# Last expert pair loaded in finer pieces, output stored by quarters, and the gate/up products of every pair reordered

## The edit

In the last pair alone ("b" of the last body): gate/up chunks 6 and 7 hold row block 6 of both experts and row block 7 of both, in place of two blocks of one expert each (`load_step`); TensorE waits for each just before its block. Down chunks 10 and 11 come as four quarters of 1 MB, one row block of both experts each (`load_halves`), and the products go row block by row block in place of column half by column half (`last_quarters`). In the other pairs, row blocks 6 and 7 are both finished for banks 0 and 2 before banks 1 and 3 are taken. The output is stored in four quarters, each as soon as its own add is done, without the drain and the flag of VectorE.

```diff
@@ -441,7 +441,7 @@
         mask_ready = sem("mask_ready")
         flag_ready = sem("flag_ready")
         stored = sem("stored")
-        out_ready = sem("out_ready")
+        half_landed = [sem(f"half_landed{i}") for i in range(2)]
 
         weights_used = sem("weights_used")
         gate_up_done = sem("gate_up_done")
@@ -592,6 +592,15 @@
                     m = max(m for m in range(BODY_CHUNKS) if SLOT_OF[m] == SLOT_OF[n])
                     wait_used(i - 1, m // PAIR_CHUNKS, m % PAIR_CHUNKS)
 
+            def load_halves(c, j):
+
+                e0 = j * 4 + 2
+                dst = moe_slot(1, c).rearrange("p (k e m) -> p k e m", k=2, e=2)
+                for kk in range(2):
+                    row = (4 + 2 * (c - 10) + kk) * P
+                    src = a["w_down"][0, bass.ds(e0, 2), row:row + P, :].rearrange("e p m -> p e m")
+                    sp.dma_start(dst[:, kk, :, :], src).then_inc(moe_chunk_landed(1, c) if kk else half_landed[c - 10], 16)
+
             def load_moe(b, c, j):
 
                 e0 = j * 4 + 2 * b
@@ -606,13 +615,25 @@
                         .rearrange("e (p k) m -> p (e k m)", k=4)
                 sp.dma_start(moe_slot(b, c), src).then_inc(moe_chunk_landed(b, c), 16)
 
-            def load(i, j, n):
+            def load_step(c, j):
+
+                src = a["w_gu"][0, bass.ds(j * 4 + 2, 2), 6 * P:8 * P, :]\
+                    .rearrange("e (p k) m -> p e k m", k=2)[:, :, c - 6, :]
+                sp.dma_start(moe_slot(1, c).rearrange("p (e m) -> p e m", e=2), src)\
+                    .then_inc(moe_chunk_landed(1, c), 16)
+
+            def load(i, j, n, last=False):
                 wait_slot(i, n)
-                load_moe(n // PAIR_CHUNKS, n % PAIR_CHUNKS, j)
+                if last and n >= BODY_CHUNKS - 2:
+                    load_halves(n % PAIR_CHUNKS, j)
+                elif last and n in (PAIR_CHUNKS + 6, PAIR_CHUNKS + 7):
+                    load_step(n % PAIR_CHUNKS, j)
+                else:
+                    load_moe(n // PAIR_CHUNKS, n % PAIR_CHUNKS, j)
 
             def body(i, j, last):
                 for n in range(MOE_SLOTS, BODY_CHUNKS):
-                    load(i, j, n)
+                    load(i, j, n, last)
                 if not last:
                     for n in range(MOE_SLOTS):
                         load(i + 1, j + 1, n)
@@ -644,12 +665,14 @@
             with sp.If(over > SLOTS):
                 with sp.Fori(1, PASSES) as p:
                     one_pass(p)
-
-
-            sp.wait_ge(out_ready, 1)
-            for t in range(TT):
-                sp.dma_start(out[0, t * P:(t + 1) * P, :], x[:, t, :]).then_inc(stored, 16)
-            sp.wait_ge(stored, 16 * TT)
+                sp.wait_ge(misc_out["dve"], MISC_COUNT["dve"] * (PASSES * BODIES + 1))
+
+
+            for n in range(4):
+                sp.wait_ge(misc_out["dve"], MISC_COUNT["dve"] * BODIES + MISC_ORD[f"add_b{n}"])
+                t, r = n % 2, slice(n // 2 * W, (n // 2 + 1) * W)
+                sp.dma_start(out[0, t * P:(t + 1) * P, r], x[:, t, r]).then_inc(stored, 16)
+            sp.wait_ge(stored, 16 * 4)
 
 
         @block.gpsimd
@@ -1111,7 +1134,7 @@
                 end(pe.matmul(b[:, 0:TT * EXPERTS], ones[:, :], mask.rearrange("p t e -> p (t e)"),
                               start=True, stop=True))
 
-            def gate_up(i, b, p):
+            def gate_up(i, b, p, last=False):
 
 
                 s = "ab"[b]
@@ -1119,6 +1142,20 @@
                     pe.wait_ge(member_ready, (i + p) * 2 + 2)
                 for g in range(2):
                     gather(i, s, b, g)
+
+                def products(k, n, w):
+                    for e in range(2):
+                        r = slice(e * SLOTS, (e + 1) * SLOTS)
+                        ins = pe.matmul(bank[n][r, :], xT[:, k, r], w[e][:, n * 512:(n + 1) * 512],
+                                        start=False, stop=k == KT - 1, skip_group_check=True)
+                        if n == 3 and by_step and k == 6 and e == 1:
+                            ins.then_inc(weights_used, 1)
+                        elif n == 3 and k % 2 and (e == 0 or k < KT - 1) and not (by_step and k == 7):
+                            ins.then_inc(weights_used, 1)
+                    if k == KT - 1 and n in (2, 3):
+                        ins.then_inc(gate_up_done, 1)
+
+                by_step = last and b == 1
                 for k in range(KT):
                     if k % 4 == 0:
                         wait_misc_out(pe, i, f"gather_{s}{k // 4}")
@@ -1126,20 +1163,25 @@
                         scatter(i, "a", 0, (1, 3, 4, 5).index(k))
                     if k == 6:
                         turn(i, f"turn_{s}", b, p)
+                    if by_step and k >= 6:
+                        wait_moe_chunk(pe, i, b, k)
+                        w = [moe_slot(b, k)[:, e * 2 * FF:(e + 1) * 2 * FF] for e in range(2)]
+                        for n in (0, 2, 1, 3):
+                            products(k, n, w)
+                        continue
                     if k % 2 == 0:
                         wait_moe_chunk(pe, i, b, k)
                         wait_moe_chunk(pe, i, b, k + 1)
-                    w = [moe_slot(b, k // 2 * 2 + e)[:, k % 2 * 2 * FF:(k % 2 + 1) * 2 * FF] for e in range(2)]
-                    for n in (0, 2, 1, 3):
-                        for e in range(2):
-                            r = slice(e * SLOTS, (e + 1) * SLOTS)
-                            ins = pe.matmul(bank[n][r, :], xT[:, k, r],
-                                            w[e][:, n * 512:(n + 1) * 512],
-                                            start=False, stop=k == KT - 1, skip_group_check=True)
-                            if k % 2 and n == 3 and (e == 0 or k < KT - 1):
-                                ins.then_inc(weights_used, 1)
-                        if k == KT - 1 and n in (2, 3):
-                            ins.then_inc(gate_up_done, 1)
+                        w = [[moe_slot(b, k // 2 * 2 + e)[:, kk * 2 * FF:(kk + 1) * 2 * FF] for e in range(2)]
+                             for kk in range(2)]
+                    if k < 6:
+                        for n in (0, 2, 1, 3):
+                            products(k, n, w[k % 2])
+                    elif k == 7:
+                        for pair in ((0, 2), (1, 3)):
+                            for kk in (6, 7):
+                                for n in pair:
+                                    products(kk, n, w[kk % 2])
 
             def turn(i, name, b, p):
 
@@ -1151,13 +1193,16 @@
                                        ident[:, :])
                 misc_end(ins)
 
-            def hidden_turn(i, name, b, half):
+            def hidden_turn(i, name, b, half, blocks=False):
                 o = open_misc(pe, i, name)
                 pe.wait_ge(hid_ready, i * 4 + 2 * b + half + 1)
                 for m in range(4):
 
                     c = 4 * P * half + m
-                    ins = pe.transpose(o[:, m * P:(m + 1) * P], hid[:, c:c + 4 * P - 3:4], ident[:, :])
+                    rows = hid[:, c:c + 4 * P - 3:4]
+                    if blocks:
+                        rows = hid[:, (4 * half + m) * P:(4 * half + m + 1) * P]
+                    ins = pe.transpose(o[:, m * P:(m + 1) * P], rows, ident[:, :])
                 misc_end(ins)
 
             def down_bias(i, b):
@@ -1167,9 +1212,31 @@
                     pe.matmul(bank[4 + n][:, :], select_rows(b, n), bias_down[32 * n:32 * n + 32, :],
                               start=True, stop=False, skip_group_check=True)
 
-            def down(i, b, s):
+            def last_quarters(i, p):
+
+                wait_misc_out(pe, i, "hidT_b1")
+                for kk in range(4):
+                    if kk % 2:
+                        wait_moe_chunk(pe, i, 1, 10 + kk // 2)
+                    else:
+                        pe.wait_ge(half_landed[kk // 2], p * 16 + 16)
+                    w = moe_slot(1, 10 + kk // 2).rearrange("p (k e m) -> p k e m", k=2, e=2)[:, kk % 2, :, :]
+                    for n in range(2):
+                        for e in range(2):
+                            r = slice(e * SLOTS, (e + 1) * SLOTS)
+                            ins = pe.matmul(bank[4 + n][r, :], hidT[:, 4 + kk, r], w[:, e, n * 512:(n + 1) * 512],
+                                            start=False, stop=kk == 3, skip_group_check=True)
+                        if kk == 3:
+                            ins.then_inc(y_done, 1)
+                    if kk == 1:
+                        ins.then_inc(weights_used, 1)
+
+            def down(i, b, s, p, last):
 
                 for half in range(2):
+                    if half and b and last:
+                        last_quarters(i, p)
+                        return
                     for e in range(2):
                         wait_moe_chunk(pe, i, b, 8 + 2 * half + e)
                     wait_misc_out(pe, i, f"hidT_{s}{half}")
@@ -1187,7 +1254,7 @@
```

(10 more changed lines are left out.)

## What the kernel has to compute

```
t = h.reshape(256, 1024)
logits = t @ w_r + b_r                      # 32 experts
top_v, top_i = top_k(logits, 4);  top_w = softmax(top_v)
comb = one_hot(top_i, 32) weighted by top_w, summed        # (256, 32)
for e in range(32):
    gu = t @ w_gu[e] + b_gu[e]              # 1024 x 2048 weights
    g, u = split(gu);  g = min(g, 7);  u = clip(u, -7, 7)
    hdn = (u + 1) * (g * sigmoid(1.702 * g))
    y = hdn @ w_dn[e] + b_dn[e]             # 1024 x 1024 weights
    acc += comb[:, e] * y
out = x + g2 * acc
```

## Where the time went without the edit

| | |
|---|---|
| measured time, median | 1296.98 us |
| the profiled execution's own time | 1298.09 us |
| span of its trace | 1296.3 us |
| PE busy | 1221.3 us, 94% |
| DVE busy | 408.7 us, 32% |
| ACT busy | 172.2 us, 13% |
| bytes moved, mean rate | 475.73 MB, 367 GB/s |
| chain that ended last | PE 68%, DMA 23%, DVE 4%, ACT 2% |

### Profiler output for the unedited kernel

The page is one execution under the profiler, slowest core; times in us unless marked ns, Lnnn a source line. Parts: engine busy times, 40 slices in busy tenths (PEclk is TensorE's granted clock), DMA queues, the critical chain, the costliest instruction groups (busy, mean ns, idle before and its releaser), DMA issues.

```text
span 1296.3 us, 13989 instructions
## 1 busy us (share of the span) xinstructions
PE 1221.3 (94%) x5550; PEld 579.1 (45%) x5550; DVE 408.7 (32%) x774; ACT 172.2 (13%) x311; POOL 33.0 (3%) x50
## 2 busy tenths in 40 slices
PE   5999999999999999999999998989999998989996
PEld 1777478887543243334334333433333332333432
DVE  5178895884422211120221102120311211120212
ACT  3222004231221010010101001000100010010100
POOL 3300100001000000000000000000000000000000
PEclk9999999999999999999999999999999999999998
DMA  9943442879499999999999999999999999999994
GB/s 375 383 168 116 145 164 98 312 286 399 164 374 424 388 428 429 429 429 429 429 429 428 429 428 429 428 429 429 429 428 429 429 429 429 428 429 428 427 427 174
DMA packets 49362, 475.73 MB, mean 367 GB/s; under 512 B 3905, under 2 KB 4065, under 8 KB 22706
## 3 DMA queue, kind: packets, MB, share of 16 engines
q1 hardware_dynamic: 48082, 471.26, 87.3%
q0 software_dynamic: 1248, 4.03, 0.9%
HBM read 474.22 MB, written 1.05 MB: 367 GB/s over the span
## 4 chain that ended last, share of the span: by engine, by line
PE 68%; DMA 23%; DVE 4%; ACT 2%; issue 1%; SPq 0%; ACTq 0%; DVEq 0%
PE bank L1136 21%; PE bank L1182 15%; DMA ring_sb<-w_down 13%; PE bank L836 10%; DMA ring_sb<-w_gu 9%; PE bank L1081 4%; PE bank L997 3%; PE bank L1198 3%; PE bank L845 3%; PE bank L1026 2%; PE bank L1095 1%; DVE area_sb L2056 1%; DVE area_sb L1800 1%; ACT area_sb L1442 1%; PE bank L761 1%
## 5 line engine op out<-in xcount | busy, mean ns | idle before, releaser
L1136 PE MATMUL bank<-ring_sb,area_sb 128*64 128x512 f32 x1536 | 400.2, 598 | 13.9 <-DMA ring_sb<-w_gu 13.9
L1136 PEld LDWEIGHTS bank<-ring_sb,area_sb 128*64 128x64 f32 x1536 | 124.9, 137 | 223.0 <-issue 213.2
L1182 PE MATMUL bank<-ring_sb,area_sb 128*64 128x512 f32 x640 | 175.5, 603 | 8.2 <-DMA ring_sb<-w_down 8.2
L1136 PE MATMUL bank<-area_sb 128*64 128x512 f32 x512 | 171.2, 594 | 0.0
L836 PE MATMUL bank<-area_3h_sb,ring_sb 128*128 128x256 f32 x704 | 154.2, 379 | 0.0
L836 PEld LDWEIGHTS bank<-area_3h_sb,ring_sb 128*128 128x128 f32 x704 | 133.2, 190 | 20.1 <-issue 1.8
L2056 DVE TENSOR_SCALAR area_sb<-bank 128x512 f32<-128x512 f32 x32 | 22.0, 688 | 319.1 <-PE bank L1136 319.1
L2080 DVE TENSOR_TENSOR area_sb<-area_sb,bank 128x512 f32<-128x512 f32 x64 | 44.0, 688 | 211.8 <-PE bank L1198 211.8
L2087 DVE TENSOR_TENSOR area_sb<-bank,area_sb 128x512 f32<-128x512 f32 x32 | 22.1, 692 | 220.1 <-PE bank L1182 220.1
L1182 PEld LDWEIGHTS bank<-ring_sb,area_sb 128*64 128x64 f32 x640 | 54.0, 138 | 82.7 <-issue 82.4
L1451 ACT ACTIVATE area_sb<-area_sb 128x512 f32<-128x512 f32 x32 | 20.1, 630 | 504.2 <-DVE area_sb L2056 504.2
(11 more groups left out here) (276 smaller groups left out, 799.8 us busy)
## 6 DMA issues: line engine op xcount, KB each, us to landing
ring_sb<-w_gu SPq DMA_DIRECT2D x96, 2048.0 KB, 25.5
ring_sb<-w_down SPq DMA_DIRECT2D x40, 2048.0 KB, 25.5
area_sb<-w_gu SPq DMA_DIRECT2D x32, 2048.0 KB, 28.4
area_sb<-w_down SPq DMA_DIRECT2D x16, 2048.0 KB, 20.1
ring_sb<-w_in SPq DMA_DIRECT2D x14, 2048.0 KB, 9.8
ring_sb<-w_ada SPq DMA_DIRECT2D x12, 2048.0 KB, 10.2
area_3h_sb<-w_down SPq DMA_DIRECT2D x8, 2048.0 KB, 35.4
ring_sb<-w_branch SPq DMA_DIRECT2D x3, 2048.0 KB, 9.4
```

Source lines behind the costliest of these rows:

```text
L1136: ins = pe.matmul(bank[n][r, :], xT[:, k, r], w[e][:, n * 512:(n + 1) * 512], start=False, stop=k == KT - 1, skip_group_check=True)
L1182: ins = pe.matmul(bank[4 + n][r, :], hidT[:, k, e * SLOTS:(e + 1) * SLOTS], w[e][:, kk, n * 512:(n + 1) * 512], start=False, stop=k == KT ...
```

## Measured

New time over old: 0.996, so close to no change.

The kernel after took 1291.79 us, the median of five runs (1290.95 to 1293.36), beside 1296.98 us of the kernel before (five runs, 1295.6 to 1298.27): a ratio of 0.996, 95% interval 0.9949 to 0.997, so 5.2 us faster (3.9 to 6.6). Measured once more with the experiments it was 0.9951 (0.9938 to 0.9965). The profiled execution gives 1291.79 us for a span of 1290.0 us, 6.3 us shorter than the span before.

The account below looks back on a forecast made before the run. Weights arriving at about 428 GB/s were taken to bound the expert loop; 0.3 + 0.8 + 2.5 - 0.1 = 3.5 us gained, to about 1293.5, with 1293.4 us predicted, range 1291.3 to 1295.4.

Parts of the forecast that it names:

- the 1.0 us that the sum had ahead of the store: Terms before the output store: 0.3 us in the pair before last, 0.8 at row block 6, less 0.1 for scatters.
- The store, said to be worth 2.5 us: End of kernel: storing by quarters gains 1.6 us from the issue and some 0.9 from the bytes, 2.5 in all.
- Reordering the products of the earlier pairs only makes those waits longer: Expert loop: weights arrive without a break, so the new order gains nothing before the waits end at 1198.28 us.
- 0.3 us from the order in the pair before last: Pair before last: first half finished two products earlier, so TensorE loses the 0.30 us wait before its first transposes.
- 0.8 us from row block 6 loaded by rows: Last pair: row block 6 no longer waits for the chunk landing at 1257 us and starts 0.79 us earlier.
- The down quarters relieve nothing now: Last pair: no gain, as TensorE shows no DMA wait there; they keep shifted products from meeting a late chunk.
- The clock dip, given one in four to vanish for 1.6 us: Last pair's down products: 16 matmuls took 5.27 us at half clock; if that goes, 1.6 us more, one in four.
- Scatters 0.1 us later: Scatters may start 0.1 us later, as the first column half of y is done late; taken off the gain.

## Review

### Why the prediction was right on the side and short on the size

Forecast were 1293.4 us (1291.3 to 1295.4) and a gain of 3.5 us; measured were 1291.79 us and a gain of 5.2 us, 6.4 in a second batch. The side and the range held, but steps of the sum failed, some too high and some too low, and that the range held is in part luck: of the 1.0 us that the sum had ahead of the store hardly anything arrived in the way it was forecast, while 3.0 us came in another way. The main causes of the gain are two: the store by quarters, 2.5 us when it alone was added to the kernel before (1295.15 against 1297.55 us), and a second down half in the last pair that starts 3.0 us earlier in the trace. Of these 3.0 us the order of the products alone gave 1.35 (a weight stream 1.1 us earlier, and a clock dip that was gone); the rest came only with the down weights in quarters. Quarters without the new order were not run.

- **The store, said to be worth 2.5 us: right within its interval.** Four quarter stores, three of them issued before the last add ended, gained 2.5 us (1.3 to 3.6) by themselves. In the trace after, the last issue ends 0.4 us behind the last add (1285.99 and 1285.63) where it ended 2.4 us behind it before (1291.09 and 1288.66), and the final wait for the stores fell from 4.8 to 3.6 us. That is 2.1 and 1.2 us in this pair of traces, where the sum had 1.6 for the issue and 0.9 for the bytes. A store of 512 KB took 4.3 us to land, one of 256 KB 2.4 us. The Trainium skill, in "DMA: Bandwidth & Descriptors", section "Anatomy of one DMA — SWDGE (gpsimd) path", gives each DMA (on the path it describes there, another than this one) about 2 us of fixed cost, mostly the confirmation of the last byte. The trace agrees in so far as most of the last wait is not bytes: it took 3.6 us, and from 1287.5 us to the end at 1290.0 the DMA never moved more than 66 GB/s in a quarter of a microsecond.
- **"Reordering the products of the earlier pairs only makes those waits longer": wrong at the start of the loop.** The weight stream was taken to be unbroken through the whole loop, by its mean of 428 GB/s. It breaks once, at 425 us, in the first pairs, where TensorE sets the pace and a slot is freed late. With the first column half of each pair finished earlier, TensorE's idle time in such a pair fell from 1.52 to 0.69 us, the rate from 418 to 440 us rose from 368 to 386 GB/s, and the issues that followed came 0.9 us sooner, in the pair before last 1.3 (0.9 to 1.4 over all six traces with the new order). With the order alone changed the rate rose to 385, with the store alone it was 363. In the DMA-bound rest of the loop the statement held: the waits for weights doubled from 22.1 to 45.5 us.
- **0.3 us from the order in the pair before last: not there.** The wait of 0.30 us before the transposes went, but the down products then waited 0.93 us for their weights, and the pair's second down half 1.88 us more.
- **0.8 us from row block 6 loaded by rows: right where it was looked at, worth nothing at the end.** The wait of 0.79 us vanished, and the next wait took its place: the first down half stood 1.92 us until its own weights had landed at 1266.06 us. Without the row blocks the kernel took 1290.2 us against 1291.07 with them on the same chip, which are not apart (0.9946 and 0.9951 of the time before, with intervals that overlap). The step that failed is the one that carried the gain to the end without asking when the next weights land.
- **"The down quarters relieve nothing now": wrong for the changed kernel.** They were priced at zero because TensorE showed no wait for those weights before. It was masked: the last weight bytes came between 1275 and 1276 us, and TensorE, slowed by a clock dip (a stretch of granted clock at 1.2 in place of 2.4 GHz), reached the second down half at 1276.83. The trace before shows it (window, length, busy time and instructions of each engine, granted clock, DMA share, GB/s):

```profile
1275.00:1276.00 1.00, 1.00 (x8) 0.31 (x6) 0.00 (x0) 0.00 (x0) 0.00 (x0) 1.00 0.19 82
1276.00:1277.00 1.00, 1.00 (x8) 0.43 (x6) 0.00 (x0) 0.00 (x0) 0.00 (x0) 1.00 0.00 0
```

In the kernel after it is ready at 1273.80. With two loads of 2 MB instead, it started at D + 916.8 instead of D + 914.7, where D is the first issue of down weights: 2.1 us later. That is read from one trace of each; the measured times (0.9966 of the time before without the quarters, 0.9951 with them) have intervals that overlap.
- **The clock dip, given one in four to vanish for 1.6 us.** It did vanish: the 16 matmuls took 3.65 us at full clock in place of 5.27, in which the granted clock was at half from 1268 to 1270 us and at 0.68 of full over the whole stretch, not at half throughout. It was there in both traces with the old order of products and in none of the six with the new one, so the change seems to take it away, and one in four was low. But by itself it would have given little. With the old chunks and no dip (the order alone changed) the second down half waited for its weights at D + 916.49; those came about 1.1 us later before, at D + 917.6, an estimate from these two traces, and it started at D + 917.84. A second working gives the same: in the two traces that wait, TensorE starts 1.1 us behind the last bytes, and before these came by 1275.5 us, D + 916.5. So 0.2 to 0.3 us of the dip showed. With the quarters the whole of the shift could be used.
- **Scatters 0.1 us later: no effect.** From the start of the second down half to the last add it is 11.14 us in both traces.

What is left open: the order alone gained 3.4 us by the measured times (2.2 to 4.5) where its trace shows 1.35 us at the second down half, and the two parts alone sum to 5.9 us, about what the whole change gained, which leaves little for the quarters. Fewer clock dips may play a part: in and behind the expert loop the two traces with the old order have seven and eight of them, the six with the new order two to five, and over all executions of the experiments the mean granted clock was 0.985 to 0.991 of full with the old order and 0.991 to 0.997 with the new. Why the order changes that, and what it is worth, no run separates.

### What to carry to other kernels

A mean rate near the peak does not prove that a stream never breaks: look at it in windows of a few microseconds, above all where full buffers hand over to the steady state, since a break cut short there moves all that follows. A wait taken away at one station is worth only what is left at the next landing, and a load that shows no wait may be a fraction of a microsecond from binding (0.2 to 0.3 us here); compare when its last bytes come with when its consumer would be ready after the change. At the end of a kernel, let finished parts of the output go while the last are computed, so that only a small transfer stands behind the last operation.

### What was not expected of the hardware

The finer loads ran somewhat slower. In the kernel after, the stream moved 399, 399, 410, 416 and 401 GB/s in the 2 us windows from 1262 to 1272 us, against 426, 442, 426, 426 and 410 before, and though it was 1.1 us ahead, its last bytes also came between 1275 and 1276 us. The last bytes arrived by D + 915.4 with the old loads and the new order, D + 915.8 with the row blocks, D + 916.2 to 916.4 with the quarters, and D + 916.5 with both; D is again the first issue of down weights. The finer loads read shorter runs of memory (8 KB for the row blocks and 4 KB for the quarters, in place of 16 KB); whether that or something else about them costs the time was not separated. The quarters pay not by an earlier end of the stream but because TensorE can begin on the first of them. The later bytes also fit what the row blocks did: without them the first down half started 0.2 to 0.3 us earlier, counted from D.
